# 2x2 block products in a transformer block: where the weight sums and token sums are made

**Profile.** The page is one execution under the profiler, slowest core; times in us unless marked ns, Lnnn a source line. Parts: engine busy times, 40 slices in busy tenths (PEclk is TensorE's granted clock), DMA queues, the critical chain, the costliest instruction groups (busy, mean ns, idle before and its releaser), DMA issues.

```text
span 1534.0 us, 25604 instructions
## 1 busy us (share of the span) xinstructions
PE 1451.6 (95%) x9772; PEld 1279.8 (83%) x9772; DVE 1028.2 (67%) x1709; ACT 795.4 (52%) x1572; POOL 430.2 (28%) x463
## 2 busy tenths in 40 slices
PE   8999999899998899999999999989997999999997
PEld 5887876679987899988898777769987899988997
DVE  6688537776669899932275577574788899722374
ACT  4556437776535555531363566676444565522463
POOL 0000000444335455400130223442354455300121
PEclk8999999999999999999999999999998999999999
DMA  9542330004052232333404211412322333243321
GB/s 365 196 153 84 123 151 10 2 2 166 1 179 69 84 111 93 101 138 96 147 5 165 69 59 39 166 40 71 110 97 69 90 104 101 95 158 95 117 83 56
DMA packets 44363, 155.63 MB, mean 101 GB/s; under 512 B 4801, under 2 KB 7249, under 8 KB 43858
## 3 DMA queue, kind: packets, MB, share of 16 engines
q1 hardware_dynamic: 37986, 128.99, 25.4%
q0 software_dynamic: 5248, 24.10, 4.2%
q10 hardware_dynamic: 1008, 0.89, 0.2%
HBM read 145.58 MB, written 8.39 MB: 100 GB/s over the span
## 4 chain that ended last, share of the span: by engine, by line
PE 70%; DVE 16%; issue 5%; ACT 5%; DMA 1%; POOL 1%; DVEq 0%; SPq 0%; ACTq 0%; POOLq 0%
PE B L306 16%; PE B L307 15%; PE B L308 15%; PE CROW_P L306 5%; PE CROW_P L308 5%; PE CROW_P L307 5%; PE B L2133 2%; DVE WL L1359 2%; ACT T L779 2%; PE B L2408 1%; PE CROW_P L2212 1%; DVE WADA L1392 1%; DVE AL L1630 1%; DVE SUM_L L1734 1%; DVE XN L1716 1%
## 5 line engine op out<-in xcount | busy, mean ns | idle before, releaser
L1359 DVE TENSOR_TENSOR WL<-RAW,WH 128x1024 fp32r<-128x1024 f32 x110 | 140.0, 1278 | 152.4 <-ACT WH L779 152.1
L308 PE MATMUL B<-UH,WL 128*128 128x256 f32 (+1 forms) x656 | 216.2, 330 | 0.0
L306 PE MATMUL B<-UH,WH 128*128 128x512 f32 (+1 forms) x528 | 182.3, 345 | 10.6 <-DVE WL L1359 9.7
L779 ACT ACTIVATE T<-B 128x256 f32<-128x256 f32 (+5 forms) x250 | 110.6, 442 | 152.6 <-PE B L308 103.1
L779 ACT ACTIVATE WH<-RAW 128x1024 fp32r<-128x1024 f32 x110 | 115.8, 1058 | 123.8 <-DMA RAW<-in_stream 113.1
L307 PE MATMUL B<-UL,WH 128*128 128x512 f32 (+1 forms) x528 | 179.7, 340 | 0.0
L620 POOL TENSOR_TENSOR T<-T,T 128x256 f32<-128x256 f32 x60 | 54.7, 911 | 318.0 <-ACT T L779 317.1
L308 PEld LDWEIGHTS B<-UH,WL 128*128 128x128 f32 x656 | 126.3, 193 | 10.9
L306 PEld LDWEIGHTS B<-UH,WH 128*128 128x128 f32 x528 | 101.0, 191 | 24.2 <-DVE WL L1359 7.3
L1734 DVE TENSOR_TENSOR SUM_L<-T,W7H 128x512 fp32r<-128x512 f32 x96 | 115.5, 1221 | 4.9 <-ACT W7H L779 3.2
L307 PEld LDWEIGHTS B<-UL,WH 128*128 128x128 f32 x528 | 101.1, 191 | 10.6
(11 more groups left out here) (501 smaller groups left out, 4691.2 us busy)
## 6 DMA issues: line engine op xcount, KB each, us to landing
RAW<-in_stream SPq DMA_DIRECT2D x190, 512.0 KB, 3.5
WADA<-in_w_ada SPq DMA_DIRECT2D x8, 1024.0 KB, 16.7
x_kept<-X POOLq DMA_DIRECT2D x6, 1024.0 KB, 9.0
RAW_T<-in_stream SPq DMA_DIRECT2D x12, 512.0 KB
X<-x_kept POOLq DMA_DIRECT2D x6, 1024.0 KB, 7.1
RAW<-in_stream SPq DMA_DIRECT2D x16, 384.0 KB, 3.2
WADA<-in_w_ada SPq DMA_DIRECT2D x2, 2048.0 KB, 10.5
W<-in_w POOLq DMA_DIRECT2D x2, 2048.0 KB, 11.5
```

What stands on the lines that cost most here:

```text
L306: nc.tensor.matmul(out, lh, rh, start=start, stop=False, **kw)
L308: return nc.tensor.matmul(out, ll, rh, start=False, stop=stop, **kw)
L779: return nc.scalar.activation(out, in_, func, **kw)
L1359: tt(WL[:, d % SLOTS, :], RAW[:, d % SLOTS, :], WH[:, d % SLOTS, :], ALU.subtract).then_inc(w_lo, 1)
```

**Starting point.**

- median of 3 runs: 1528.45 us (1527.55 to 1529.05)
- profiled execution: 1535.79 us
- its span, first to last instruction: 1534.0 us
- mean granted clock of TensorE: 0.979 of full speed
- busy: TensorE matmuls: 1451.6 us
- busy: VectorE: 1028.2 us
- busy: ScalarE: 795.4 us
- busy: GpSimd: 430.2 us

**Computes.**

```python
def swiglu(x, w_gate, w_up, w_down):
    return (jax.nn.silu(x @ w_gate) * (x @ w_up)) @ w_down
# d_model 1024, d_ff 2816, fp32; called with f1 and again with f2 weights
f = swiglu(rms_norm(h, g_ffn1_pre[i]), w_ffn1_gate[i], w_ffn1_up[i], w_ffn1_down[i])
```

**Modification.** GpSimd adds nothing any more. Of the four weight sums of a round two are made by transfers that add to what lies in SBUF (`accum_op=ALU.add`): SyncE loads a3 into P5's buffer, and GpSimd's queue then adds a4 to it from HBM; for P7 GpSimd's queue adds a1 from HBM to the up tile's first half. The other two, P6 = P5 + a1 (`second_sum`) and P3 = P6 + a2 (`fourth_sum`), are made by VectorE, and so are the four token sums (`t_sum`). P5 of pair 7 gets a buffer of its own (`SUM_7`). The signs of sums are turned so that all weight sums are additions; the halves are put together by subtractions for it. VectorE's order before and in the rounds is rewritten around the sums, and ScalarE makes the high parts of the token sums one chunk earlier. The diff, cut:

```diff
         SUM_L = {(n, e): at(f"SUM_L{t}", OFF_T + t * 2 * KB, [P, SEQ], F32R) for n, ts_ in SUM_AT.items() for e, t in enumerate(ts_)}
+        SUM_7, SUM_7L = hb("SUM_7", 70, [P, SEQ]), hb("SUM_7L", 70, [P, SEQ], F32R)
...
+        first_here, first_added, third_added = pair_here[2:4], (decay_here, w1_here), (w1_rest, tabs_here)
...
         def seven_source(d0, p, name):
 
+            if name == "P5" and p == SEVEN + 1:
+                return SUM_7[:, :], SUM_7L[:, :]
...
+        def wait_added(eng, p, d0, name):
+
+            if name == "P5":
+                eng.wait_ge(first_added[p % 2], added(p, d0))
+            else:
+                eng.wait_ge(third_added[p % 2], added(p, d0, 1 if p % 2 == 0 else 3))
...
                 at_7 = seven_of(d)
                 if at_7 and at_7[2] == 1:
-                    if at_7[1] == SEVEN:
-                        wait(sp, E["n_rstd"], 2 if at_7[0] == D_F1 else 6)
-                    else:
+                    d0, p, _ = at_7
+                    if p == SEVEN:
+                        wait(sp, E["n_rstd"], 2 if d0 == D_F1 else 6)
+                    elif p >= SEVEN + 2:
+                        seven_wait(sp, d0, PRODUCT_AT[p - 2, "P5"], E["st"], mm)
+                    sp.dma_start(seven_source(d0, p, "P5")[0], a["stream"][d, :, 0:512]).then_inc(first_here[p % 2], 16)
+                    if p > SEVEN:
                         sp.wait_ge(mm, d - 6 + 1)
...
-                def t_sum(to, x, y, ready):
-                    wait(pool, E["xn"], 8 * w + ready)
-                    E["t_sum"].mark(nc.gpsimd.tensor_tensor(TF[:, to, :, :], x, y, ALU.subtract))
...
                 for p in range(SEVEN, FT):
                     g, u = d0 + 2 * p, d0 + 2 * p + 1
-                    n = 4 * SEVENS * w + 4 * (p - SEVEN)
-                    a1, a2 = raw_tile(g)[:, 0:512], raw_tile(g)[:, 512:1024]
-                    a3, a4 = raw_tile(u)[:, 0:512], raw_tile(u)[:, 512:1024]
-                    s1, s2, s4 = (T[SUM_AT[name][p % 2]][:, :] for name in ("P5", "P6", "P3"))
+                    pool.wait_ge(first_here[p % 2], added(p, d0))
+                    pool.dma_start(seven_source(d0, p, "P5")[0], a["stream"][u, :, 512:1024],
+                                   accum_op=ALU.add).then_inc(first_added[p % 2], 16)
                     pool.wait_ge(*HERE[u])
                     if p >= SEVEN + 2:
-                        seven_wait(pool, d0, PRODUCT_AT[p - 2, "P5"], E["st"], mm)
-                    elif p == SEVEN + 1:
-                        pool.wait_ge(f_h, gains + SEVEN)
-                    E["s_sum"].mark(nc.gpsimd.tensor_tensor(s1, a3, a4, ALU.add))
-                    pool.wait_ge(*HERE[g])
-                    if p >= SEVEN + 2:
-                        seven_wait(pool, d0, PRODUCT_AT[p - 2, "P6"], E["st"], mm)
-                    else:
-                        pool.wait_ge(f_h, gains + p - 1)
-                    wait(pool, E["s_sum"], n + 1)
-                    E["s_sum"].mark(nc.gpsimd.tensor_tensor(s2, s1, a1, ALU.subtract))
-                    E["s_sum"].mark(nc.gpsimd.tensor_tensor(a3, a1, a3, ALU.subtract))
-                    if p >= SEVEN + 2:
-                        seven_wait(pool, d0, PRODUCT_AT[p - 2, "P3"], E["st"], mm)
-                    wait(pool, E["s_sum"], n + 2)
-                    E["s_sum"].mark(nc.gpsimd.tensor_tensor(s4, a2, s2, ALU.subtract))
+                        seven_wait(pool, d0, PRODUCT_AT[p - 2, "P7"], E["s_hi"], w_hi)
+                    pool.dma_start(seven_source(d0, p, "P7")[0], a["stream"][g, :, 0:512],
+                                   accum_op=ALU.add).then_inc(third_added[p % 2], 16)
...
-                    dst, src, ready = ((T2H, TF[:, 1], 3), (T3H, TF[:, 2], 2), (T4H, TF[:, 3], 4),
+                    dst, src, ready = ((T2H, TF[:, 1], 2), (T3H, TF[:, 2], 3), (T4H, TF[:, 3], 4),
...
                 def seven_hi(q):
 
                     p, name = PRODUCTS[q]
-                    if name in SUM_AT or name == "P7":
-                        wait(act, E["s_sum"], 4 * SEVENS * w + 4 * (p - SEVEN) + {"P5": 1, "P6": 2, "P7": 3, "P3": 4}[name])
+                    if name in ("P5", "P7"):
+                        wait_added(act, p, d0, name)
+                    elif name in ("P6", "P3"):
+                        wait(act, E["s_sum"], sum_count(d0, p, name))
...
-                    if c in (8, 9, 10):
-                        t_hi(c - 8)
+                    if c in (7, 8, 9):
+                        t_hi(c - 7)
...
+                def t_sum(n):
+
+                    x, y, op = ((XN[:, 0:4, 0:HALF], XN[:, 0:4, HALF:], ALU.subtract), (XN[:, 4:8, HALF:], TF[:, 0], ALU.add),
+                                (XN[:, 0:4, HALF:], XN[:, 4:8, HALF:], ALU.subtract), (XN[:, 4:8, 0:HALF], TF[:, 1], ALU.subtract))[n]
+                    wait(dve, E["xn"], 8 * w + (4 if n == 0 else 8))
+                    if n % 2 == 1:
+                        wait(dve, E["t_sum"], 4 * w + n)
+                    E["t_sum"].mark(tt(TF[:, n, :, :], x, y, op))
...
+                def second_sum(p):
+
+                    wait_added(dve, p, d0, "P5")
+                    dve.wait_ge(*HERE[d0 + 2 * p])
+                    if p >= SEVEN + 2:
+                        seven_wait(dve, d0, PRODUCT_AT[p - 2, "P6"], E["st"], mm)
+                    E["s_sum"].mark(tt(seven_source(d0, p, "P6")[0], seven_source(d0, p, "P5")[0],
+                                       seven_source(d0, p, "P1")[0], ALU.add))
+
+                def fourth_sum(p):
+
+                    wait(dve, E["s_sum"], sum_count(d0, p, "P6"))
+                    if p >= SEVEN + 2:
+                        seven_wait(dve, d0, PRODUCT_AT[p - 2, "P3"], E["st"], mm)
+                    E["s_sum"].mark(tt(seven_source(d0, p, "P3")[0], seven_source(d0, p, "P6")[0],
+                                       seven_source(d0, p, "P2")[0], ALU.add))
...
-                    wait(dve, E["s_sum"], 4 * SEVENS * w + 4 * (p - SEVEN) + {"P5": 2, "P4": 1, "P1": 3}.get(name, 4))
...
-                for c in range(12):
-                    if 4 <= c < 10:
+                for c in range(10):
+                    if c >= 4:
                         lo_of_weights(d0 + c + 2)
-                    if c in (10, 11):
-                        t_lo(2 * c - 17)
-                        seven_lo(c - 8)
-                        t_lo(2 * c - 16)
+                    if c == 9:
+                        t_lo(0)
                     evict(c)
                     if c < 2:
                         lo_of_weights(d0 + c + 4)
@@ -1774,13 +1800,25 @@
                     if c in (1, 3, 4, 5):
                         for k in range(2):
                             normed({1: 0, 3: 2, 4: 4, 5: 6}[c] + k)
-                    if c in (8, 9):
-                        t_lo(c - 8)
-                    if c == 9:
-                        t_lo(2)
-                        seven_lo(0)
-                        seven_lo(1)
+                    if c in (4, 6, 7, 8):
+                        t_sum({4: 0, 6: 1, 7: 2, 8: 3}[c])
+                second_sum(SEVEN)
+                t_lo(1)
+                fourth_sum(SEVEN)
+                t_lo(3)
+                seven_lo(0)
+                t_lo(2)
+                seven_lo(1)
+                t_lo(4)
+                seven_lo(2)
+                seven_lo(3)
+                t_lo(5)
+                evict(10)
+                evict(11)
+                hidden(11)
+                t_lo(6)
                 seven_lo(4)
+                hidden_lo(SEVEN - 1)
                 for p in range(SEVEN, FT):
                     q = PRODUCT_AT[p, "P1"] + 7
                     if p == SEVEN:
@@ -1796,8 +1834,12 @@
                     if p > SEVEN:
                         hidden_half(p - 1, 0)
                     lows(0)
-                    if p > SEVEN:
+                    if p == SEVEN:
+                        second_sum(p + 1)
+                    else:
                         hidden_lo(p - 1)
+                    if p + 1 < FT:
+                        fourth_sum(p + 1)
...
                     up_half(p)
                     hidden_half(p, 1)
+                    if p + 2 < FT:
+                        second_sum(p + 2)
                     lows(6)
                     lows(7)
```

More of the change, by code:

```diff
@@ L508, in seven_mark, with added, sum_count @@
                 ev.mark(ins)
+        def added(p, d0, before=1):
+            return 16 * (before + SEVENS // 2 * (d0 == D_F2) + (p - SEVEN) // 2 + 1)
+        def wait_added(eng, p, d0, name):
[3 more added lines that the diff above has]
+                eng.wait_ge(third_added[p % 2], added(p, d0, 1 if p % 2 == 0 else 3))
+        def sum_count(d0, p, which):
+            return 2 * SEVENS * (d0 == D_F2) + 2 * (p - SEVEN) + {"P6": 1, "P3": 2}[which]
         def copy_count(d0, p, which):
@@ L640, in sums, with sevens @@
                         sum_n(t, k)
-            def sevens(d0, t, gains):
+            def sevens(d0, t):
                 w = int(d0 == D_F2)
```

(29 more changed lines are left out.)

2 lines of the change are left out of this document (1 added, 1 removed).

**Outcome.** New time over old: 0.975, so faster.

| | before | after |
|---|---|---|
| median of 4 runs | 1528.75 us (1527.55 to 1530.73) | 1490.62 us (1489.38 to 1491.24) |
| profiled execution | 1535.79 us | 1491.02 us |
| its span | 1534.0 us | 1487.7 us |
| mean granted clock | 0.979 | 0.990 |

The changed kernel takes 0.975 of the time of the one before (95% interval 0.973 to 0.977), 38.1 us less. The forecast was 1487.4.

What follows compares the result with a forecast made beforehand. TensorE's waits and slow clock, 52.9 us over two feed-forwards, were taken as what the change can move; savings of 19.15 and 21.85 us, together 41.0, off the median 1528.45 gave 1487.4 us, range 1477 to 1506.

Steps and rivals of the forecast that it cites:

- (a): Last low parts before the stage: slow beside GpSimd's token sums, 3.45 us for 1024 columns against 1.21 alone.
- (b): First round of each stage: P6 waits 2.61 and 3.70 us, P4 6.16 in the first, VectorE nearly full.
- (c): Later rounds: P6 starts 0.38 us late each round because VectorE's low parts are slow; ends without GpSimd's reads.
- the gate tile's margin of 1.6 us: In a round, the gate tile that P6's sum reads lands at 6.6 us, 1.6 before need; new traffic may eat that.
- the 1.0 us per stage that I left for late loads: Later rounds: an estimated 1 us lost per stage to late loads, with 0.85 us of room swallowing most lateness.
- X: Time of P5's accumulating 256 KB transfer in a round, taken as 4.2 us, with ends 3.2 and 8.2.
- the free 7.8: Chain from P5 to P5 two rounds on: 12.4 us plus the transfer against 20.16, so free up to 7.8.
- rival C: Accumulating transfer slow: 1506 us (chance 0.06), or 1555 us (chance 0.07); slower than before from 10.7 us per transfer.
- the forecast's formula: Round time once P5's accumulating transfer exceeds 7.8 us: 6.2 us plus half the transfer's time.
- I count no slow clock: First rounds: behind P6's waits, forecast 2.7 and 2.1 us, no fall of the clock was counted.
- B: Crowded DMA engines or VectorE's fuller order keep P6 about 0.4 us late in 28 later rounds: 1498 us, chance 0.20.
- D: Slow low parts are not GpSimd's doing; sums add 28 x 1.0 us more: about 1555 us, chance 0.05.

Runs made afterwards that it cites:

- the repeated profile: The kernel before, unchanged, profiled a second time: 1527.82 us, span 1525.8.
- Two pieces: Changed kernel with P5's adding transfer cut in two, the second sent only when the first has landed: 1524.55 us, ratio to before 0.997.
- Three pieces: Changed kernel with P5's adding transfer cut into 176, 176 and 160 columns, each sent after the one before has landed: 1581.93 us, ratio to before 1.032.
- repeated changed kernel: The changed kernel as it is, run once more beside a version with mended orders: 1491.00 us, ratio to before 0.976.
- three orders: Changed kernel 1491.00 us; its first- and last-round orders mended, 1489.10; then 2.4 us of VectorE's first-round work moved behind the half up product, 1490.33.

**Why the prediction was right.**

**What bounds the kernel, and the lateness.** Right: neither busy share set the time but waits and the slow clock behind them, counted as 53 us. The fills of GpSimd's tiles, with the old orders, gave back as much as the whole change, so (a), (b) and (c) have one cause in the main, which the prediction put down for (a) and (c) only from durations. Place (c) is larger than 0.38 us a round: in the repeated profile the 28 later rounds are 13.0 us over 10.08 each, where 28 x 0.38 gives 10.6.

**A round.** Low parts of 512 columns at 0.69 us, forecast so (the group's mean is 689 ns); P6 no longer 0.38 us late, 28 rounds of 10.08. VectorE waited for the gate tile 8 times from 480 to 640 us, by 1.2 us at most, so the gate tile's margin of 1.6 us did not quite hold, but the room behind it did: TensorE never waited for that, and the 1.0 us per stage that I left for late loads was 0.

**The transfers.** X is 4.7 us where I took 4.2 from the plain row, below the free 7.8. It was hidden, and making it plain changed nothing. An adding transfer at half rate, for which the prediction has X = 8.4 us, is not what the traces show: it takes 1.2 to 1.5 times the plain one's time (4.7 against 3.8, 5.8 against 4.0). The price at which rival C turns was set too high. Two pieces make X about 5.0 + 3.7 = 8.7 us in the medians and 9.1 in the round shown, for which the forecast's formula gives 13 to 19 us back; 34 us came back, nearly all of the gain. So the turn lies near X = 9 and not at 10.7. The formula's terms for the load (3.0 against a median of 3.6) and for the step between transfers are too small, it works with medians where single rounds are up to 2 us slower, and it has no slow clock in it. Three pieces went 53 us beyond before.

**The joints.** No wait for low part 11, as forecast. P6 of the first round was forecast 2.7 and 2.1 us late and waited 2.56 and 2.10. The walk through the orders held: silu forecast 2.2 us behind the stage's start, measured 475.62 - 473.49 = 2.1; the snapshot 6.55 behind it, measured 6.47. (The profile puts the wait's end down to VectorE's low part for P6, which ends within 0.1 us of that snapshot.)

One step of the joints failed, "I count no slow clock". It rested on the weight load of 0.19 us behind the wait of 2.61, and a few loads on the clock had fallen there too. In the changed kernel it fell behind both waits of P6 (0.89 in 477 to 492 us, 0.81 in 1133 to 1142), by the prediction's own sign a miss on the joints, and 16 and 15 matmuls start 0.21 us apart instead of 0.12 behind them, 1.5 and 1.4 us more. P4, forecast 1.65 us late without a slow clock, waits 0 and 0.57, since TensorE comes to it later by itself. In the second feed-forward of the repeated changed kernel the clock did not fall, and P4 waited 1.49. In each case P4 starts about 0.1 us behind VectorE's half up product, so the slow clock mostly fills time that P4 would have waited. That stage took 165.84 us against 166.44 with the fall: the failed step costs 0.6 us, and it hardly shows in the sum. The end of the stage was forecast 0.9 us late and has a wait of 0.81.

**The sum.** Forecast lateness 6.25 + 5.65 = 11.9 us, measured 5.12 + 5.16 = 10.3. In the parts that the prediction follows, 52.9 - 10.3 = 42.6 us went where 41.0 were forecast. The medians differ by 38.1. The term that was mis-sized is the 52.9: the profile of before lay 7.3 us above its median, and the prediction took its saving off both alike. The repeated profile, at the median, has 6.7 us less lateness; counted from it those parts give 46.2 - 10.3 = 35.9 us.

The other 2.2 us of the 38.1 lie ahead of the stages. From the repeated profile's span to the changed kernel's, the stages are 28.8 us shorter, the first starts 5.1 us sooner (478.61 to 473.49) and the second 4.2 us sooner behind the first: 38.1. Ahead of the stages that is 9.3 us where 7.2 were counted. Some 1.5 us of the difference are a slow clock that the repeated profile has behind the wait ahead of the second stage, and the first profile had not:

```profile
1137.90 0.20 PEld L306 LDWEIGHTS B<-UH,WH 128*128 128x128 f32 x1 [2.66 <-DVE WL L1359]
...
1138.41 0.33 PEld L306 LDWEIGHTS B<-UH,WH 128*128 128x128 f32 x1
```

So 41.0 - 6.7 + 1.6 + 2.2 = 38.1: the lateness was over-counted by 6.7, what remains by 1.6, and 2.2 were missed. That these partly cancelled was luck, though with the 6.7 alone the time would have been 1494 us, still in the range.

**The rivals.** B did not come: no later round was late. C did not come either: X was 4.7 us, about half of what turns it. D is excluded by the fills.

**What to carry to other kernels.**

When VectorE's instructions with two SBUF inputs show a median far above their minimum, look what GpSimd reads at the time. Replace its reads by fills once: that gives the gain to be had from any other place for the work before one is built. Judge an engine's order by the wait that remains somewhere, not by the one that went: if three orders leave the same wait at three places, try less work. And count a forecast's savings from a profile that lies at the median of the runs.

**What the runs showed of the hardware.**

An adding transfer from HBM into SBUF of 256 KB lands in 4.7 to 5.8 us in the median (plain 3.8 to 4.0), and GpSimd is busy 859 ns issuing it instead of 539. A GpSimd fill of 128x512 takes 528 ns, and VectorE's low parts beside it stay at 690; an addition of the same size takes 1.4 to 1.7 us in the mean, and VectorE's low parts of sums beside it take 1.22 to 1.80 us. And the clock is not told by the length of a wait alone: behind 2.10 us of it at the same P6 it fell in one execution (0.81 in 1133 to 1142 us) and stayed at 1.00 in the other. It need not show in the first weight load behind the wait either: behind 2.61 and 2.62 us at P6 of the kernel before, that load took 0.19 us, and those 0.5 to 0.7 us later took 0.33.
